# Reordering three engines' work per head in a delta-net pipeline, with the head loop written out

**Profile.** One profiled execution on the slowest core, in us unless ns is written; L12 is line 12 of the kernel. 1 busy time (PEld: TensorE's weight loads), 2 busy tenths in 40 slices (PEclk: granted clock), 3 DMA queues, 4 the chain that ended last, 5 costly groups with the idle time before them and its releaser, 6 DMA issues. The chain is left out here.

```text
span 1841.1 us, 26487 instructions
## 1 busy us (share of the span) xinstructions
PE 1598.2 (87%) x9748; PEld 1335.5 (73%) x9748; DVE 1008.2 (55%) x1491; ACT 699.1 (38%) x1227; POOL 301.1 (16%) x244
## 2 busy tenths in 40 slices
PE   4999799996989888887799999879989569999980
PEld 4999688886767766666588888668877558888860
DVE  4344357774554444454333333563326459999985
ACT  3222133343433433433322232413342047777751
POOL 2144114440423333321000000000000010000002
PEclk6999999998999899997599999999999579999995
DMA  5422212220211111110133333505310759999943
GB/s 162 132 69 68 69 47 69 68 69 12 81 47 35 36 35 44 38 47 1 58 91 103 92 94 100 171 2 193 103 25 1 275 209 381 401 400 401 399 151 141
DMA packets 219153, 226.50 MB, mean 123 GB/s; under 512 B 9536, under 2 KB 165312, under 8 KB 218944
## 3 DMA queue, kind: packets, MB, share of 16 engines
q1 hardware_dynamic: 215616, 212.79, 35.2%
q0 software_dynamic: 3456, 12.58, 1.8%
HBM read 209.11 MB, written 16.25 MB: 122 GB/s over the span
## 5 line engine op out<-in xcount | busy, mean ns | idle before, releaser
L257 PE MATMUL bank<-xhi,ring_lo 128*128 128x512 f32 x960 | 353.2, 414 | 31.6 <-DVE g_acc L1318 22.4
L257 PEld LDWEIGHTS bank<-xhi,ring_lo 128*128 128x128 f32 x960 | 185.6, 193 | 73.1 <-issue 25.4
L257 PE MATMUL bank<-xT_lo,ring_lo 128*128 128x512 f32 x448 | 179.1, 400 | 0.0
L257 PE MATMUL bank<-yT_lo,ring_lo 128*128 128x512 f32 (+1 forms) x448 | 169.8, 379 | 0.0
L272 PE MATMUL bank<-ring_lo,yT_lo 128*128 128x256 f32 x448 | 127.2, 284 | 0.0
L257 PE MATMUL bank<-m_yhi,ring_lo 128*128 128x512 f32 x384 | 122.6, 390 | 0.0
L245 DVE TENSOR_TENSOR ring_lo<-ring,ring_lo 128x1024 fp32r<-128x1024 f32 x52 | 64.0, 1234 | 105.9 <-ACT ring_lo L240 105.4
L240 ACT ACTIVATE ring_lo<-ring 128x1024 fp32r<-128x1024 f32 x80 | 84.3, 1056 | 91.2 <-PE bank L257 86.7
L245 POOL TENSOR_TENSOR ring_lo<-ring,ring_lo 128x1024 fp32r<-128x1024 f32 x28 | 66.3, 2367 | 190.0 <-ACT ring_lo L240 190.0
L257 PEld LDWEIGHTS bank<-yT_lo,ring_lo 128*128 128x128 f32 x448 | 84.8, 189 | 16.6
L257 PEld LDWEIGHTS bank<-xT_lo,ring_lo 128*128 128x128 f32 x448 | 86.9, 194 | 12.2
(11 more groups left out here) (436 smaller groups left out, 3857.5 us busy)
## 6 DMA issues: line engine op xcount, KB each, us to landing
ring<-in_mix_w_in SPq DMA_DIRECT2D x104, 512.0 KB, 3.8
yT<-in_moe_w_gate SPq DMA_DIRECT2D x8, 2048.0 KB, 12.9
yT<-in_moe_w_up SPq DMA_DIRECT2D x8, 2048.0 KB, 13.9
yT<-in_moe_w_down SPq DMA_DIRECT2D x8, 2048.0 KB, 12.6
w<-in_moe_w_gate SPq DMA_DIRECT2D x8, 2048.0 KB, 14.4
w<-in_moe_w_up SPq DMA_DIRECT2D x8, 2048.0 KB, 14.1
w<-in_moe_w_down SPq DMA_DIRECT2D x8, 2048.0 KB, 12.5
expert_rows<-e_ye SPq DMA_DIRECT2D x16, 512.0 KB, 10.5
```

The costliest lines, as they stand in the source:

```text
L257: ins = nc.tensor.matmul(psum[j % 2][:, 0:cols], a, b[:, k, :], start=(k + m == 0), stop=(k == KT - 1 and m == 2))
```

**Starting point.**

- time, median of 3 runs: 1837.11 us (1836.87 to 1842.03)
- the profiled execution: 1842.93 us, span 1841.1 us
- busy over the span: TensorE, VectorE, ScalarE, GpSimd: 1598.2, 1008.2, 699.1, 301.1 us
- head 3 to 4, from output to output: 657.57 to 712.23 us
- one tap on VectorE (line 1318): 747 ns, 9 a head
- ScalarE: weight split (line 240), tap (1126), tanh (1130): 1057, 686, 631 ns
- ScalarE: the gate's two operations (lines 1137, 1138): 587 and 590 ns
- GpSimd: weight remainder (line 245): 2367 ns

**Task.**

```python
def gated_deltanet_branch(qkv, z, a, b, conv_w, a_log, dt_bias, norm_w):
    qkv = jax.nn.silu(causal_depthwise_conv(qkv, conv_w))          # 4 taps
    q, k, v = jnp.split(qkv, [GDN_HEADS * GDN_DK, 2 * GDN_HEADS * GDN_DK], axis=-1)
    ...
    q = q * lax.rsqrt(jnp.sum(jnp.square(q), -1, keepdims=True) + RMS_EPS) * GDN_DK ** -0.5
    k = k * lax.rsqrt(jnp.sum(jnp.square(k), -1, keepdims=True) + RMS_EPS)
    log_a = -jnp.exp(a_log.astype(jnp.float32)) * jax.nn.softplus(a.astype(jnp.float32) + dt_bias)
    beta = jax.nn.sigmoid(b.astype(jnp.float32))
    # S_t = a_t S_{t-1} (I - beta_t k_t k_t^T) + beta_t k_t v_t^T,  o_t = q_t^T S_t
    o = chunked_gated_delta_rule(q, k, v, log_a, beta)
    o = o * lax.rsqrt(jnp.mean(jnp.square(o), -1, keepdims=True) + RMS_EPS) * norm_w
    o = o * jax.nn.silu(z.astype(jnp.float32)).reshape(bsz, seq, GDN_HEADS, GDN_DV)
```

**Patch.** All engines' bodies are written out for eight heads in place of a loop of two iterations and four bodies. On TensorE a fill goes ahead of `kb_turned`, and the increments of an unused semaphore go. On ScalarE, GpSimd and VectorE the order within a head's body changes.

```diff
-            def bodies(eng, body):
-                with eng.Fori(0, GH // 2 - 2) as ii:
-                    for u in range(2):
-                        body(ii * 2 + u, u, True, True, True)
-                body(GH - 4, 0, True, True, True)
-                body(GH - 3, 1, True, True, False)
-                body(GH - 2, 0, True, False, False)
-                body(GH - 1, 1, False, False, False)
+            def bodies(body):
+                for h in range(GH):
+                    body(h, h % 2, h < GH - 1, h < GH - 2, h < GH - 3)
...
 # TensorE, levels
-                            pe.sem_inc(q_["lev_go"], 1)
...
+                            fill(2 if l == 4 else 1)
                             if l == 5 and prep:
                                 kb_turned(h + 1)
-                            fill(2 if l == 4 else 1)
...
 # ScalarE
                     def body(h, p, prep, gemm, split):
-                        if prep:
-                            gate(h + 1, 1 - p)
-                        if gemm:
-                            g.split_hi(act, 1, h + 2, hi)
                         for l in range(1, LEVELS):
...
                                 if l == 1:
+                                    gate(h + 1, 1 - p)
                                     sq_k(h + 1)
...
                             if gemm:
+                                if l == 3:
+                                    g.split_hi(act, 1, h + 2, hi)
...
                         for n in range(1, NT):
                             sq_o(h, n)
+                        if gemm:
+                            tanh(1, h + 2)
+                            tap(2, h + 2)
+                            if split:
+                                g.split_hi(act, 0, h + 3, hi)
+                        act.wait_ge(q_["ro_done"], h + 1)
+                        for n in range(NT):
+                            ins = nc.scalar.activation(o[:, n, :], o[:, n, :], ACT.Copy, scale=ro[:, 1, n:n + 1])
+                        ins.then_inc(q_["on_ready"], 1)
                         if prep:
                             copy_t(h + 1)
                         if gemm:
-                            tanh(1, h + 2)
-                        act.wait_ge(q_["ro_done"], h + 1)
-                        for n in range(NT):
-                            ins = nc.scalar.activation(o[:, n, :], o[:, n, :], ACT.Copy, scale=ro[:, 1, n:n + 1])
-                        ins.then_inc(q_["on_ready"], 1)
-                        if gemm:
-                            tap(2, h + 2)
-                            if split:
-                                g.split_hi(act, 0, h + 3, hi)
                             tanh(2, h + 2)
...
 # GpSimd
-                        if gemm:
-                            g.split_lo(pool, nc.gpsimd, 1, h + 2, hi)
                         if prep:
                             norms(h + 1, 1 - p)
                             pool.wait_ge(q_["dec_psum"], h + 1)
                             log_decays(h + 1)
                         if gemm:
+                            g.split_lo(pool, nc.gpsimd, 1, h + 2, hi)
                             g.split_lo(pool, nc.gpsimd, 2, h + 2, hi)
...
 # VectorE, the chain over the chunks n and what follows
+                            if gemm and n == 3:
+                                taps(1, h + 2, ms=(2,))
...
                             outputs(h, n)
+                            if gemm and n == 2:
+                                taps(1, h + 2, ms=(1,))
+                        if gemm:
+                            taps(1, h + 2, ms=(3,))
                         if prep:
                             first_tt(h + 1)
-                        if gemm:
-                            taps(1, h + 2)
-                        if prep:
                             score_q(h + 1, 1 - p)
                         if gemm:
+                            taps(2, h + 2)
                             silu(1, h + 2, p)
                             silu(0, h + 2, p)
+                            silu(2, h + 2, p)
                         dve.wait_ge(q_["oT_psum"], h + 1)
                         nc.vector.scalar_tensor_tensor(out=yT[:, 0, ds(h, 1), :].rearrange("p a c -> p (a c)"), in0=C[:, :], scalar=nw_g[:, 0:1], in1=sz[:, p, :],
                                                        op0=ALU.mult, op1=ALU.mult).then_inc(q_["y_done"], 1)
-                        if gemm:
-                            taps(2, h + 2)
-                            silu(2, h + 2, p)
```

More of the change, by code:

```diff
@@ L915, in program @@
                      "kbT_psum kbT_done lla_ready dec_psum dec_done dek_done score_psum at_done x0 atT_done tt_zero eps_set t0_psum t0_done cl_ready "
-                     "lev_go lev_x_psum lev_x lev_y_psum lev_t lev_tt ks_psum qs_psum qs_done r_done vn_psum vn_done kv_psum state o_psum o_done sqo ro_in ro_done "
+                     "lev_x_psum lev_x lev_y_psum lev_t lev_tt ks_psum qs_psum qs_done r_done vn_psum vn_done kv_psum state o_psum o_done sqo ro_in ro_done "
                      "on_ready oT_psum y_done x_moved").split()
@@ L1116, in _ @@
                     fill(10)
-                    bodies(pe, body)
+                    bodies(body)
                 @block.scalar
@@ L1209, in body @@
                             sq_o(h, n)
-                        if prep:
-                            copy_t(h + 1)
                         if gemm:
                             tanh(1, h + 2)
+                            tap(2, h + 2)
+                            if split:
+                                g.split_hi(act, 0, h + 3, hi)
                         act.wait_ge(q_["ro_done"], h + 1)
@@ L1217, in body @@
                         ins.then_inc(q_["on_ready"], 1)
+                        if prep:
+                            copy_t(h + 1)
                         if gemm:
-                            tap(2, h + 2)
-                            if split:
-                                g.split_hi(act, 0, h + 3, hi)
                             tanh(2, h + 2)
@@ L1250, in _ @@
                     tanh(2, 1)
-                    bodies(act, body)
+                    bodies(body)
                 @block.gpsimd
@@ L1309, in _, with taps @@
                     g.split_lo(pool, nc.gpsimd, 0, 2, hi)
-                    bodies(pool, body)
+                    bodies(body)
                 @block.vector
                 def _(dve):
-                    def taps(j, i, between=None):
-                        dve.wait_ge(q_["conv_acc"], i * 3 + (j + 1))
-                        for m in (1, 2, 3):
+                    def taps(j, i, between=None, ms=(1, 2, 3)):
+                        if 1 in ms:
+                            dve.wait_ge(q_["conv_acc"], i * 3 + (j + 1))
+                        for m in ms:
+                            if m > 1:
+                                dve.wait_ge(q_["conv_tap"], i * 6 + (2 * j + m - 1))
                             ins = nc.vector.scalar_tensor_tensor(out=acc[:, j, m:S], in0=psum[j % 2][:, 0:S - m], scalar=cw_g[:, 3 - m, ds(i + 8 * j, 1)],
@@ L1323, in taps @@
                                     between()
-                                dve.wait_ge(q_["conv_tap"], i * 6 + (2 * j + m))
                             else:
@@ L1472, in _ @@
                     silu(2, 1, 1)
-                    bodies(dve, body)
+                    bodies(body)
         end_phase()
```

**Outcome.** Run time went down by 3.6%.

| | before | after |
|---|---|---|
| time, median | 1838.05 us (1836.87 to 1842.03, 4 runs) | 1772.51 us (1771.19 to 1776.34, 4 runs) |
| ratio | | 0.9643, 95% interval 0.9621 to 0.9665 |
| the profiled execution | 1842.93 us, span 1841.1 us | 1773.65 us, span 1771.8 us |
| TensorE's granted clock, mean | 0.914 | 0.927 |
| output of head 0, 5, 7 at | 547.19, 820.26, 904.00 us | 540.72, 760.17, 837.06 us |

The kernel became 65.5 us faster by the medians, where 44 us were forecast. The two profiled executions are 69.3 us apart, since the one of before, 1842.93 us, was slower than all of its timed runs. The traces therefore say where the time went, and the medians how much it is.

A forecast was written before the change was run, and what follows sets the result against it. TensorE was taken to set the delta-net stage's pace: waits of 22.4, 16.2 and 5 us go, 6 us are given back, 6 us of clock gained, the loop counts nothing; 1837 - 44 = 1793 us, range 1783 to 1811.

The forecast's parts named there:

- The waits: In the delta-net stage, TensorE's waits of 22.4, 16.2 and 5 us should go, about 44 us.
- The bank waits on VectorE's taps: TensorE's waits mid-tail and at a head's start for the banks of projections 1 and 2: 22.4 us should go.
- The waits around X: At a head's start, TensorE's waits until ScalarE copies X: five of 2.27 us and one of 4.8, 16.2 us, should go.
- those for scaled keys: TensorE's wait before the transposes of the scaled keys, 5.5 us: a fill ahead of them should remove 5 us.
- A give-back of 6 us, for a tap ahead of r and fuller levels: Per head, 1 us lost to a 0.75 us tap ahead of r and ScalarE's fuller levels: 6 us.
- The clock: TensorE's clock should fall less often; of 3.3 us of clock a head a third was counted, 6 us in all.
- The written-out loop: Writing out the loop over the heads was counted as nothing.
- The rival forecast: Denser work drops TensorE's clock from 0.94 to 0.78 in six heads: 1847 us; chance of slower 0.03.

**Why the kernel became 65.5 us faster, and what the prediction of 44 us missed.**

**The main cause.** TensorE sets the pace of the delta-net stage, and in each head it stood still about 8 us for late work of VectorE and ScalarE: 1.9 us for the bank of projection 1, 2.9 us for that of projection 2, 2.3 us for the copies of X and 0.8 us for scaled keys. Behind the pauses its clock also fell to half for a while, which cost another 2.7 us in the head that was read. The new order does the late work under other matmuls. A head went from 54.6 to 43.9 us, and TensorE is now busy in all 43.9, at full clock. With three edits put back (projection 1's taps behind the state chain, projection 2's taps behind the output, gate and weight split ahead of X) the kernel took 1827.0 us, against 1772.5 us with all of the change.

**The waits: right in place, a little small in size.** The forecast was 43.6 us of waits removed. By the traces TensorE's idle time in the stage fell by 45.1 us. The bank waits on VectorE's taps, 22.4 us, all went. The waits around X fell by 21.1 us where 16.2 were counted, those for scaled keys by 4.6 where 5 were counted, and small new ones took 3.6 back.

**A give-back of 6 us, for a tap ahead of r and fuller levels: wrong.** Nothing was given back. The tap of 0.74 us does lie ahead of `g_r`, VectorE's step of the state chain for which TensorE waits next, but TensorE has a fill there. Nothing waits in the five full heads: their idle time is 0.1 us in 219.5.

**The clock: right in direction, and the term of the sum that was mis-sized most.** The prediction said that the clock would fall less often and counted a third of the lost clock, 6 us in all. TensorE's busy time for the same matmuls fell by 19.6 us in the traces, 16.6 of them in the five full heads, where the clock went from between 0.91 and 0.94 to 1.00. In the head from which the prediction worked, busy time fell from 46.6 to 43.9 us: 2.7 of the 3.3 us of lost clock were lost time, not a third of them. The reason shows in short windows behind such pauses: of 6 us at a clock of 0.50, its lower level (1.2 GHz), TensorE had work in 5.2.

The miss by the traces, which are 69.3 us apart, is 1.5 us of waits, 6 us of give-back, 13.6 us of clock, and 4.6 us outside these terms: 2.3 us behind the stage, in code that is the same, and 2.3 us of busy time ahead of head 0's output, of which 1.6 us is work that the kernel after had already done at 490 us.

That the pause brings the clock down, and that this costs time, is shown from both sides. With 21 useless matmuls laid into the two pauses at the head's start of the kernel before, the clock stayed at 1.00 in the five full heads and the kernel took 1832.6 us against 1838.7. With gate and weight split alone put back into the changed kernel, a pause of 2.2 us cost 3.6 us a head, the clock behind it being 0.57. With projection 2's taps alone put back, the busy time of a head grew in the four heads in which the clock fell, and stayed at 43.85 us in the one in which it did not. The Trainium skill, in TensorE: Matmul & The Clock Gate, section "What's actually happening", says that a clock gate sets the rate by how busy TensorE has recently been, and that it has two states. The traces agree: stretches stand at 1.00 or 0.50, or at a mean of both where a window holds the step.

How much of the 65.5 us is the clock's is known only within bounds. The traces' 19.6 us holds about 1.3 us of the loop (busy time of five heads with the loop back, 220.7 us against 219.4), so 18.3 us is left. That is likely high: the profiled execution of before was its slowest and had a mean clock of 0.914, where nine other runs had 0.917 to 0.919, and these two traces are 4 us further apart than the medians. The useless matmuls gave 6.1 us by the medians (3.3 to 7.9 us by the interval) and 11.3 us over five heads in the trace. They cost time of their own, 0.5 us in the head that was read (52.4 us, against 43.9 + 8.0), so what they gave is less than what the clock took. By themselves they don't show that 6 us was too little. That rests on the traces, and on the idle time: 65.5 - 45.1 leaves 20.4 us for the clock, the loop and what lies outside the stage.

**The written-out loop counted as nothing: nearly right.** With the loop back, the kernel took 1776.1 us, 3.6 us more. The heads inside the loop were 0.6 to 1.1 us longer, some 2.5 us by the trace, of the order of the runs' scatter.

**The rival forecast, that denser work would pull the clock down to 0.78: did not happen.** The densest stretch of the stage, five heads without a pause, is the one at 1.00. The low clocks, before and after, stand in the last two heads, where TensorE waits most.

**What to carry to other kernels.**

When one engine sets the pace and stands still at the same places in every iteration, ask of each wait which work in the other engine's list runs ahead of the one awaited, and move that under matmuls that don't need it. Price a wait on TensorE with what follows it: read the granted clock in short windows behind the pause, and add the growth of the matmuls' busy time there. The waits read from the trace of before were a good forecast here (43.6 us against 45.1), and the deduction of 6 us that no row called for was wrong. Don't expect edits put back one by one to add up to the whole: three of them cost 68.0 us one by one and 54.4 us together.

**What was not expected of the hardware.**

- The clock falls after short pauses, and not after each. A pause of 1.66 us was followed by no fall in any of five heads. One of 2.18 us was followed by a clock of 0.57 over 4 us, and all five heads with it show a mean of 0.96. With a bank wait of 2.55 us the clock fell in four heads, and in one stayed at 1.00 although 3.05 us of that head were idle. The runs here don't show what decides it.
- Spare matmuls laid into the pauses gained a little instead of costing: 1832.6 against 1838.7 us, with 21 more matmuls in each of six heads.
- The same code can meet another clock: the last head took 40.7 us at 0.50 in the trace of the changed kernel, and 36.8 us at 0.69 in that of the changed kernel with the loop put back.
